# Counting added v rows in pairs in a hybrid decoder layer

## The diff under test

TensorE increments the counter only at rows whose count is even (and at the very last), and all who wait for row n wait for the pair that holds it, `(n + 1) // 2` of them. For an odd n that pair is complete only when row n + 1 has been added.

```diff
+def pairs(rows):
+
+    return (rows + 1) // 2
...
         dve.wait_ge(S.looked, 2 * (f + 1))
         if f > 1:
-            dve.wait_ge(S.row_added, ROWS * (f - 1))
+            dve.wait_ge(S.pair_added, pairs(ROWS * (f - 1)))
...
                 elif before >= 0:
-                    hold(pool, row_added, pe_rows(before), pool_passed)
+                    hold(pool, pair_added, pairs(pe_rows(before)), pool_passed)
...
-                last.then_inc(row_added, 1)
+                if pe_rows(n) % 2 == 0 or pe_rows(n) == pe_rows(CHUNKS * ROWS - 1):
+                    last.then_inc(pair_added, 1)
...
                 if n >= DIAGS:
-                    act.wait_ge(row_added, pe_rows(n - DIAGS))
+                    act.wait_ge(pair_added, pairs(pe_rows(n - DIAGS)))
...
             def copy_y(c):
-                act.wait_ge(row_added, ROWS * (c + 1))
+                act.wait_ge(pair_added, pairs(ROWS * (c + 1)))
...
             def end_y():
-                dve.wait_ge(row_added, pe_rows(CHUNKS * ROWS - 1))
+                dve.wait_ge(pair_added, pairs(pe_rows(CHUNKS * ROWS - 1)))
```

More of the change, by code:

```diff
@@ L264, in build @@
     S.taken = nc.alloc_semaphore("taken")
-    S.row_added = nc.alloc_semaphore("row_added")
+    S.pair_added = nc.alloc_semaphore("pair_added")
     S.weighted = nc.alloc_semaphore("weighted")
@@ L1290, in phase1 @@
         sem("dotted"), sem("gelued"), sem("diagonal"), sem("y_begun"), sem("y_copied"))
-    weighted, row_added = S.weighted, S.row_added
+    weighted, pair_added = S.weighted, S.pair_added
     pool_passed = sem("pool_passed")
```

## The program it belongs to

```python
# D = 1024, 1024 tokens in chunks of 128, 8 heads x top 16 = 128 experts per token
def hybrid_mixer(x, ...):      # attention (8 heads of 64) beside a convolution of 31 taps
    ...
    return x + jnp.einsum('bse,ed->bsd', mixed, w_out)

def peer_ffn(xn, wq, sub_k1, sub_k2, u_tab, v_tab):
    def chunk(xc):
        ...                                   # queries, scores, two rounds of top_k
        experts = jnp.take_along_axis(cidx, pos, axis=-1)
        gates = jax.nn.softmax(top_s, axis=-1)
        u_sel = u_tab[experts]
        act = jax.nn.gelu(jnp.einsum('chkd,cd->chk', u_sel, xc).astype(jnp.float32), approximate=False)
        w = (gates * act).astype(xc.dtype)
        v_sel = v_tab[experts]
        return jnp.einsum('chk,chkd->cd', w, v_sel)
```

## Where the time went without the edit

| | before |
|---|---|
| median of three runs | 3398.86 us |
| lowest, highest | 3393.75, 3402.45 us |
| the profiled execution | 3379.64 us |
| its span in the trace | 3377.8 us |
| TensorE matmul busy | 2770.4 us (82%) |
| VectorE busy | 2064.2 us (61%) |
| Pool busy | 1989.2 us (59%) |
| ScalarE busy | 875.8 us (26%) |
| gather queue, share of the 16 DMA engines | 84.5% |
| mean DMA rate | 332 GB/s |

### Profiler output for the unedited kernel

The page is one execution under the profiler, slowest core; times in us unless marked ns, Lnnn a source line. Parts: engine busy times, 40 slices in busy tenths (PEclk is TensorE's granted clock), DMA queues, the critical chain, the costliest instruction groups (busy, mean ns, idle before and its releaser), DMA issues.

```text
span 3377.8 us, 30104 instructions
## 1 busy us (share of the span) xinstructions
PE 2770.4 (82%) x7609; PEld 1246.3 (37%) x7609; DVE 2064.2 (61%) x5229; ACT 875.8 (26%) x2053; POOL 1989.2 (59%) x2062
## 2 busy tenths in 40 slices
PE   8999688778887888688887888789877988677677
PEld 4445234233442334233432444234432434222222
DVE  2267666755666566766667666767666755744443
ACT  2341321124112321144113431144112531111111
POOL 1000466666666666766666666666666666766665
PEclk9999799998999999999989999999998999999999
DMA  6111899999999999999999999999999999999998
GB/s 223 34 36 60 313 375 355 353 366 372 359 361 357 369 366 360 351 363 355 362 364 342 364 362 356 350 364 375 358 361 352 358 358 357 360 369 377 356 375 330
DMA packets 320463, 1121.47 MB, mean 332 GB/s; under 512 B 36465, under 2 KB 44681, under 8 KB 320296
## 3 DMA queue, kind: packets, MB, share of 16 engines
q0 software_dynamic: 294912, 1073.87, 84.5%
q1 hardware_dynamic: 25384, 45.72, 3.9%
HBM read 1111.01 MB, written 8.45 MB: 331 GB/s over the span
## 4 chain that ended last, share of the span: by engine, by line
issue 22%; PE 21%; DVE 12%; another core or an unknown queue 11%; DMA 11%; POOL 9%; ACT 4%; POOLq 0%; DVEq 0%; ACTq 0%
PE psum L1484 14%; DMA ring_v<-in_peer_v,experts 6%; DVE ring_u L1795 5%; POOL ring_v L1385 5%; DMA ring_u<-in_peer_u,experts 4%; POOL ring_u L1385 4%; PE psum L987 1%; PE psum L966 1%; PE psum L1416 1%; ACT diag L1628 1%; PE psum L1432 1%; PE psum L1442 1%; PE psum L1473 1%; DVE top_i L1109 1%
## 5 line engine op out<-in xcount | busy, mean ns | idle before, releaser
L1484 PE MATMUL psum<-ring_v,diag 128*128 128x512 f32 x4076 | 2019.6, 623 | 438.2 <-DMA ring_v<-in_peer_v,experts 310.6
L1795 DVE CUSTOM_DVE_ANT_0 ring_u<-ring_u,psum 128x1024 f32<-128x1024 f32 x1024 | 1235.9, 1217 | 633.2 <-DMA ring_u<-in_peer_u,experts 544.5
L1385 POOL DMA_INDIRECT ring_u<-in_peer_u,experts x1024 | 992.6, 969 | 725.9 <-issue 632.7
L1385 POOL DMA_INDIRECT ring_v<-in_peer_v,experts x1024 | 986.1, 963 | 652.5 <-issue 276.8
L1484 PEld LDWEIGHTS psum<-ring_v,diag 128*128 128x128 f32 x4076 | 735.5, 196 | 1467.1 <-issue 1366.5
L1628 ACT ACTIVATE diag<-ident,weights 128x128 f32<-128x128 f32 x1019 | 360.3, 392 | 894.2 <-PE psum L1484 356.5
L492 PE MATMUL psum<-w_sb,xnT 128*128 128x512 f32 x560 | 246.5, 598 | 0.0
L1751 DVE SCALAR_TENSOR_TENSOR acc<-conv_in,taps,acc 128x128 f32<-128x128 f32 x720 | 205.2, 346 | 0.4 <-remote 0.4
L987 PEld LDWEIGHTS psum<-actT,w_kept 128*128 128x128 f32 x1024 | 138.0, 194 | 100.4 <-issue 83.7
L987 PE MATMUL psum<-actT,w_kept 128*128 128x128 f32 x1024 | 141.7, 278 | 35.0 <-issue 19.8
L1720 DVE TENSOR_TENSOR_SCAN log_keep<-log_keep,relu_z 128x256 f32<-128x256 f32 (+3 forms) x88 | 90.6, 1030 | 130.0 <-ACT log_keep L1561 45.7
(11 more groups left out here) (192 smaller groups left out, 1495.0 us busy)
## 6 DMA issues: line engine op xcount, KB each, us to landing
ring_u<-in_peer_u,experts POOLq DMA_INDIRECT x1024
ring_v<-in_peer_v,experts POOLq DMA_INDIRECT x1024
w_sb<-in_w_in SPq DMA_DIRECT2D x4, 2048.0 KB, 19.2
x_in<-in_x SPq DMA_DIRECT2D x8, 512.0 KB, 4.3
w_kept<-in_w_out SPq DMA_DIRECT2D x1, 4096.0 KB, 13.3
h_res<-in_x SPq DMA_DIRECT2D x8, 512.0 KB
w_kept<-in_peer_wq SPq DMA_DIRECT2D x1, 4096.0 KB, 14.4
wo_sb<-in_w_out SPq DMA_DIRECT2D x1, 4096.0 KB, 12.6
```

The lines of the kernel that those rows point to most:

```text
L1385: nc.gpsimd.indirect_dma_start(ring[kind][:, at, :], None, peer_u[0] if kind == "u" else peer_v[0], bass.IndirectOffsetOnAxis(S.experts[c ...
L1484: last = nc.tensor.matmul(y_ps[:, j * BANK:(j + 1) * BANK], diag[:, e % DIAGS, :], ring["v"][:, n % RING["v"], j * BANK:(j + 1) * BANK], s ...
L1795: nc.vector.tensor_tensor_reduce(out=row, in0=row, in1=hn, scale=1.0, scalar=0.0, op0=ALU.mult, op1=ALU.add, accum_out=dots[:, e:e + 1]).t ...
```

## Timing with the edit

Change in run time: +0.31%.

| | before | after |
|---|---|---|
| median | 3394.73 us (31 runs) | 3405.81 us (31 runs) |
| lowest, highest | 3382.51, 3408.27 us | 3395.36, 3413.45 us |
| ratio | | 1.0031, 95% interval 1.0021 to 1.0041 |
| span of the profiled execution | 3377.8 us | 3407.4 us |

The kernel became 0.31% slower, about 11 us. The two profiled executions lie 29.6 us apart, far more than the medians, because the one of before (3379.64 us) is faster than all 31 timed runs; differences between the two pages are to be read with that in mind.

The account below looks back on a forecast made before the run. The prediction took the kernel to be bound by the expert gathers on the DMA engines. It added 22 us for Pool's waits and nothing for signals or ScalarE: 3399 + 22 = 3421 us; it gave 3418 us, between 3390 and 3465.

Parts of the forecast that it names:

- Bound by the gathers: From 1920 to 2300 us, DMA engines busy 0.96 at 361 GB/s limit the time; TensorE is busy 323 us of 380.
- Signals are free: On TensorE, the change takes away one signal in two, which was said to cost no time in any row.
- ScalarE's longer wait is hidden: At ScalarE's diagonals, 126 waits for TensorE, 357 us; staying six rows or more ahead, nothing added for them.
- The sum, forecast about 22 us: At Pool's v gathers, about 224 us of added waits, mostly hidden by queued gathers; a tenth, 22 us, lengthens the kernel.
- a slot of 2.95 us: From 1920 to 2300 us, Pool's time per slot of one u and one v row, 129 slots.
- The tenth: Share of Pool's added waits that costs time, an estimate: 22 us; present waits stand beside DMA idle of at most a quarter.
- a stretch in the middle: The stretch from 1920 to 2300 us, with 258 gathers started by Pool, from which the prediction took its slot time.
- The upper case: If the v ring behaves as one of five rows and the gather queue runs dry at the quarter rate: 3455 us.
- The ways to a lower time: Held-back v gathers let u gathers land sooner, VectorE's 545 us wait shrinks some 3%: near 3385 us; faster given 0.12.
- the queue hide everything: Queued gathers hide all of Pool's added delay: 3400 us, called more likely than the end near 3385 us.

## Afterwards

### Why the prediction missed in size

**The cause.** The change made the kernel 0.31% slower (1.0021 to 1.0041) because Pool starts v gathers later, and for no other reason that shows. With every row signalled and Pool alone waiting for pairs the kernel took 1.0037 times the time before (1.0023 to 1.0051); with ScalarE alone waiting for whole groups of four it took 0.9995 (0.9983 to 1.0007). Waits in pairs with all signals kept gave 1.0028 (1.0014 to 1.0042), so the signals that the change leaves out neither cost nor save anything measurable.

**Bound by the gathers: right.** The prediction took the DMA engines, busy 0.96 of the time, and not TensorE or Pool, for what limits the time. The gathers' own DMA time hardly moved (2854 us before, 2859 us after), and the profiled span grew by time in which no gathers ran.

**Signals are free, ScalarE's longer wait is hidden: right, but one reason was not.** The prediction put both at nothing, the second because ScalarE stays six rows or more ahead of TensorE. Both outcomes are shown by the runs just told. The lead is not: already before the change TensorE waited for a diagonal 93 times, 120 us in all. With ScalarE in fours it was 91 times and 123 us, so these waits did not grow. Where ScalarE waited in fours, its wait for TensorE rose from 357 to 581 us and TensorE's wait for v rows stayed at 308 us (311 before).

**The sum, forecast about 22 us: mis-sized; 11 us measured.** The prediction reckoned that half of Pool's 152 waits for TensorE would each grow by a slot of 2.95 us, 76 x 2.95 = 224 us, and that a tenth of this would reach the end. This product is the step that failed. (The time that was given, 3418 us, lies 3 us below the sum of 3421 us.) The delays do not add up: a wait that grows makes the next ones shorter. At the end of the kernel Pool waited 3.43 us for a completed pair and started the next v gather 0.30 us after the first had ended. As Pool works in program order and was busy for 1989 us before and after, its idle time as a whole can grow only by what the span grows. Its waits ended by TensorE, by VectorE and by "remote" (a releaser that the profile does not name) rose from 468 to 494 us together. On one chip they were 510 us with ScalarE in fours, which costs nothing, 526 us with both in pairs and 555 us with Pool alone in pairs. So 16 to 45 us were added and not 224; single executions scatter by 25 us, but not by ten times that. Nor does this sum price the loss: with Pool alone in fours it was 547 us, no more than in pairs, and the kernel took 1.0201 times the time before. The tenth was an estimate, and no run measured what share of a delay is hidden: that both factors were off in opposite ways, and how far, stays open.

**The end of the kernel, which the prediction did not price apart: overlooked.** It worked from a stretch in the middle, with u and v gathers queued behind each other. At the end of the kernel only v gathers are left, and there the ring is all that fills the queue. From the start of the last u gather to the end it took 44.3 us before and 47.6 us after. On another chip it took 45.6 us with Pool's waits as before, and 50.5 and 49.0 us in the two kernels in which Pool waits in pairs with all signals kept. So 3 to 5 of the 11 us come from the last 1.4% of the time, as far as single executions tell. Waiting in fours only for the last 20 v gathers made the kernel 0.62% slower (0.40 to 0.84%), nearly a third of the 2.0% of fours at all v gathers. The rest of the change's cost, some 6 to 8 us by difference, is spread over 3 ms, and no single stretch shows it above the noise.

**The upper case, a v ring as of five rows at 3455 us, 56 us more: wrong.** A kernel in which Pool waited for one row more at every v gather, which is such a ring, took only 1.0019 times the time before (1.0004 to 1.0033), about 6.5 us. Its last stretch was 7 us longer than that of the kernel before, in single executions, which would account for all of it.

**The ways to a lower time: did not come about.** VectorE's wait for u rows was to shrink and bring 3385 us; it rose from 545 to 611 us, and on one chip it was 511 us with ScalarE alone in fours and 609 and 599 us in the two kernels with Pool in pairs, as a u gather stands behind the held v gather in Pool's order. Nor did the queue hide everything: the interval of the ratio lies above 1.

What stays open: whether the part of the cost ahead of the last stretch comes from the pairing itself or is within the noise of zero. The ring of five rows costs nothing there that can be seen, which hints that pairing matters more than the number of rows in flight, but 1.0019 and 1.0031 have overlapping intervals. The longest delay is one row in both and three rows in fours, so the runs would also fit a loss that depends on the longest delay alone.

### What to carry to other kernels

A counter that releases buffers should be raised as early and as finely as the buffers come free: the signal on TensorE's matmul cost nothing that shows here, and waiting for whole pairs cost 0.3%, for whole fours 2.0%. To price a longer wait in a ring, do not multiply the wait by the number of waits, since a longer wait makes the next one shorter; price apart the stretch in which no other stream fills the queue, above all the kernel's end. To test so small a cost, enlarge it (fours in place of pairs) and give it to one engine at a time.

### What the runs showed of the hardware

With Pool's v gathers released in fours, the same 1073.87 MB in the same 294912 packets kept the DMA engines busy 2919 us instead of 2866 us, 1.8% more, at 349 to 352 GB/s against 355 to 359 GB/s; released in pairs (2867 us), or in fours only for the last 20 gathers (83.7% of 3426.1 = 2868 us), they did not. These are single executions. How gathers are bunched can change what the packets take in the mean, and a busy share of 0.95 alone does not tell that; the rate beside it does.

In the run with fours for the last 20 gathers, TensorE's granted clock was 0.83 in the last 70 us, against 0.96 in the last 44 us before. After TensorE had idled for 5.91 us its clock was 0.50, the lower of its two levels, from 3400.9 to 3405.0 us, and 0.92 from there to 3408.7 us; after 5.01 us of idling it was 0.50 again. The twelve matmuls of 512 columns in the first of these bursts took 7.69 us, where twelve took 5.50 us in the last stretch before:

```profile
3355.92 5.50 PE L1484 MATMUL psum<-ring_v,diag 128*128 128x512 f32 x12 [1.08 <-DMA ring_v<-in_peer_v,experts]
```

So a longer wait for data was followed by slower matmuls there: TensorE was busy for 45.0 us in that stretch, where it was 35.3 us before. Some of the run's 0.6% is likely that; how much was not separated.
